# Expert loop of a hybrid encoder block: x1 kept in DRAM, four buffers for w13, halves awaited one by one

### What does this kernel compute?

```python
x = x + mixer_block(x, ...)            # y_a, y_b, y_c gated, merged, @ w_o
h = rms_norm(x, norm_ffn)
g_idx = argmax(h @ w_group + b_group)                 # 1 of 4 groups
top_logit, top_idx = top_k(exp_logits[g_idx], 2)      # 2 of its 8 experts
top_w = softmax(top_logit) * g_p
...
def expert_block(xe, e):                              # rows xe of expert e
    return (silu(xe @ w1[e]) * (xe @ w3[e])) @ w2[e]
...
y = segment_sum(yb * slot_w, slot_tok)
x = x + y
return rms_norm(x, norm_final)
```

### Which lines change?

x1 is written to DRAM (xs) before the loop and read back (x_back) at its end, 2 MB each way. The room that it held goes to half of a fourth buffer for w13, whose load (expert 3, 4 MB) is issued ahead of the loop; w2 keeps three. Half of that load, and w2 of expert 2, are issued in pieces, 4 KB a packet. TensorE waits for each half of w13 by itself. SyncE issues w13 of an expert two experts ahead of w2. The slots of an item are spread over the partitions in interleaved order. The load of the last gain (gfin) moves behind the loop, and the loop's scratch tiles move.

```diff
-        ew13 = [at(f"ew13_{b}", [P, K, 2, FF], F32, r) for b, r in enumerate((R7, R1, R0 + 16 * KB))]
+        halves = ((R7, R7 + 16 * KB), (R1, R1 + 16 * KB), (R0 + 16 * KB, R0 + 32 * KB), (R2, R4))
+        ew13 = [[at(f"ew13_{b}{h}", [P, K // 2, 2, FF], F32, halves[b][h]) for h in range(2)] for b in range(RING13)]
         ew2 = [at(f"ew2_{b}", [P, FF // P, D], F32, r) for b, r in enumerate((R3, R0, R5))]
...
-        eup = [at(f"eup{s}", [P, FF // 2], F32, R4 + 14 * KB + 1 * KB * s) for s in range(2)]
+        T_END, T_N, T_TURN, T_BUF = 0, E, E + 2, E + 2 + 2 * ITEMS
+
+        xgT = at("xgT", [P, K, 2 * SLOTS], F32, R6)
+        ey = [at(f"ey{s}", [P, FF], F32, R6 + 4 * KB + 2 * KB * s) for s in range(2)]
+        esig = [at(f"esig{s}", [P, FF // 2], F32, R6 + 8 * KB + 1 * KB * s) for s in range(2)]
+        eup = [at(f"eup{s}", [P, FF // 2], F32, R6 + 10 * KB + 1 * KB * s) for s in range(2)]
+        assert R6 + 12 * KB <= kept_from
         eact = [at(f"eact{s}", [P, FF // 2], F32, R9 + 1 * KB * s) for s in range(2)]
         eactT = [at(f"eactT{s}", [P, 2, P], F32, R9 + 2 * KB + 1 * KB * s) for s in range(2)]
-        gfin_sb = at("gfin_sb", [P, D], F32, R4)
...
+        x_back = at("x_back", [P, TT, D], F32, R7)
+        gfin_sb = at("gfin_sb", [P, D], F32, R7 + 16 * KB)
         got = [[at(f"got{k}{t}", [P, D], F32, R0 + 4 * KB * (k * TT + t)) for t in range(TT)] for k in range(2)]
...
+        xs = nc.dram_tensor("xs", [T, D], F32, kind="Internal").ap()
...
-                    sp.dma_start(ew13[b][:, k, :, :], w13[e, :, k]).then_inc(w13_ld[b], 16)
+                    sp.dma_start(ew13[b][h][:, :, :, :], w13[e, :, k]).then_inc(w13_ld[b][h], 16)
+
+            def store_x(half):
+                for t in range(TT):
+                    at_d = slice(half * D // 2, (half + 1) * D // 2)
+                    sp.dma_start(xs[t * P:(t + 1) * P, at_d], x_tok[:, t, at_d]).then_inc(S["x_stored"], 16)
 
...
+            store_x(0)
             sp.wait_ge(S["mm_done"], 2 * PEND)
             load13(2, 2)
+            sp.wait_ge(S["x1_ready"], K)
+            store_x(1)
 
             for t in range(TT):
                 sp.wait_ge(S["h2_ready"], t + 1)
                 sp.dma_start(hs[t * P:(t + 1) * P, :], h2[:, t, :]).then_inc(S["rows_stored"], 16)
-            load2(2, 2)
-
...
-            def next13(i, b):
...
-                e = RING * i + b
-
-                done = sp.value_load(tab[0:1, ds(T_END + e - RING, 1)], min_val=1, max_val=ITEMS + 1)
-
-                sp.wait_ge(w13_ld[b], 32 * i)
+            for c in range(FF // P):
+                sp.dma_start(ew2[2][:, c, :], w2[2][:, c, :]).then_inc(w2_ld[2], 16)
+            sp.wait_ge(S["x_stored"], 32 * TT)
+            for k in range(K // 2):
+                sp.dma_start(ew13[3][0][:, k, :, :], w13[3, :, k]).then_inc(w13_ld[3][0], 16)
+            sp.wait_ge(S["rows_stored"], 16 * TT)
+            load13(3, 3, 1)
+
+            def landed(turns):
+                return 16 * turns + (FIRST - 16)
+
+            def ended(e):
+                return sp.value_load(tab[0:1, ds(T_END + e, 1)], min_val=1, max_val=ITEMS + 1)
+
+            def next13(e, turn, b):
+
+                done = ended(e - RING13)
+                sp.wait_ge(w13_ld[b][0], landed(turn))
                 sp.wait_ge(S["m13_half"], done)
                 load13(e, b, 0)
+                sp.wait_ge(w13_ld[b][1], landed(turn))
                 sp.wait_ge(S["m13_done"], done)
                 load13(e, b, 1)
 
-            def next2(i, b):
-
-                e = RING * i + b
-
-                done = sp.value_load(tab[0:1, ds(T_END + e - RING, 1)], min_val=1, max_val=ITEMS + 1)
-
-                sp.wait_ge(w2_ld[b], 16 * i)
+            def next2(e, turn, b):
+
+                done = ended(e - RING)
+                sp.wait_ge(w2_ld[b], landed(turn))
                 sp.wait_ge(S["y_ps"], done)
                 load2(e, b)
 
             sp.wait_ge(S["tab_ready"], 1)
-            assert E % RING == 2
-            next13(1, 0)
-            with sp.Fori(1, E // RING) as i:
-                next13(i, 1)
-                next2(i, 0)
-                next13(i, 2)
-                next2(i, 1)
-                next13(i + 1, 0)
-                next2(i, 2)
-            next13(E // RING, 1)
-            for b in range(2):
-                next2(E // RING, b)
+            next13(4, 1, 0)
+            assert E == 2 * 12 + 8
+            with sp.Fori(0, 2) as i:
+                for b in range(12):
+                    next13(12 * i + (5 + b), 3 * i + (5 + b) // RING13, (5 + b) % RING13)
+                    next2(12 * i + (3 + b), 4 * i + (1 + b // RING), b % RING)
+            for e in (E - 3, E - 2):
+                next13(e, e // RING13, e % RING13)
+                next2(e - 2, (e - 2) // RING, (e - 2) % RING)
+            next2(E - 3, (E - 3) // RING, (E - 3) % RING)
+            next13(E - 1, (E - 1) // RING13, (E - 1) % RING13)
+            for e in (E - 2, E - 1):
+                next2(e, e // RING, e % RING)
+            sp.wait_ge(S["m13_done"], ended(E - 4))
+            for h in range(2):
+                sp.wait_ge(w13_ld[0][h], landed(E // RING13))
+            sp.dma_start(x_back[:, :, :], xs.rearrange("(t p) d -> p t d", p=P)).then_inc(S["x_back_ld"], 16)
 
...
+            pe.wait_ge(S["spread_set"], 1)
+            nc.tensor.matmul(mm[1][0][:, 0:RUN], spread[:, :], cst[:, C_SLOT:C_SLOT + RUN],
+                             start=True, stop=True).then_inc(S["slots_ps"], 1)
...
-            def up(s, w, before):
+            def up(s, w, before, turn):
 
 
                 for k in range(K):
                     for j in range(2):
                         last = nc.tensor.matmul(mm[s][0][j * SLOTS:(j + 1) * SLOTS, :], xgT[:, k, s * SLOTS:(s + 1) * SLOTS],
-                                                ew13[w][:, k, j, :], start=(k == 0), stop=(k == K - 1))
+                                                ew13[w][k // 4][:, k % 4, j, :], start=(k == 0), stop=(k == K - 1))
                     if k == K // 2 - 1:
                         last.then_inc(S["m13_half"], 1)
                         if before is not None:
                             act_T(1 - s, before)
+                        pe.wait_ge(w13_ld[w][1], turn)
                 last.then_inc(S["m13_done"], 1)
...
+            def by_buffer(buf, turn, landed, products, w=0):
+
+                if w == len(landed) - 1:
+                    pe.wait_ge(landed[w], turn)
+                    products(w)
+                    return
+                with pe.If(buf == w):
+                    pe.wait_ge(landed[w], turn)
+                    products(w)
                 with pe.Else():
-                    with pe.If(buf == 1):
-                        pe.wait_ge(landed[1], turn)
-                        products(s, 1)
...
-                buf = pe.value_load(tab[0:1, ds(n + T_BUF, 1)], min_val=0, max_val=RING - 1)
-                by_buffer(buf, turn13, w13_ld, lambda s, w: up(s, w, before), s)
+                turn = pe.value_load(tab[0:1, ds(n + (T_TURN + ITEMS), 1)], min_val=FIRST, max_val=FIRST + 16 * TURNS)
+                buf = pe.value_load(tab[0:1, ds(n + (T_BUF + ITEMS), 1)], min_val=0, max_val=RING13 - 1)
+                by_buffer(buf, turn, [w13_ld[b][0] for b in range(RING13)], lambda w: up(s, w, before, turn))
...
+            act.wait_ge(S["slots_ps"], 1)
+            act.wait_ge(S["preset_done"], 6)
+            for part, s in ((slice(0, SLOTS), 0), (slice(SLOTS, P), 1)):
+                slots = mm[1][0][part, 0:RUN].rearrange("p (i s) -> p s i", s=2)
+                A(slot_of[part, :], slots[:, s, :], ACT.Copy).then_inc(S["slots_ready"], 1)
+                A(half_of[part, :, :], slots, ACT.Copy, scale=2.0, bias=float(s)).then_inc(S["slots_ready"], 1)
             act.wait_ge(S["exp_wanted"], 1)
...
-            pool.dma_start(gfin_sb[:, :], gfin.partition_broadcast(P)).then_inc(S["gfin_ld"], 16)
...
+            for b in range(RING13):
+                for h in range(2):
+                    pool.wait_ge(w13_ld[b][h], FIRST - 16 + 16 * E // RING13)
+            pool.dma_start(gfin_sb[:, :], gfin.partition_broadcast(P)).then_inc(S["gfin_ld"], 16)
...
+            V.tensor_copy(spread[:, :].rearrange("p (s a b) -> p s a b", s=2, b=8),
+                          ident.rearrange("p (s b a) -> p s a b", s=2, b=8)).then_inc(S["spread_set"], 1)
             for part, s in ((slice(0, SLOTS), 0), (slice(SLOTS, P), 1)):
-                TS(to_128[:, part], cst[:, C_Q:C_Q + SLOTS], float(s * SLOTS), None, ALU.add).then_inc(S["preset_done"], 1)
-                slots = cst[part, C_SLOT:C_SLOT + RUN].rearrange("p (i s) -> p s i", s=2)
-                V.tensor_copy(slot_of[part, :], slots[:, s, :]).then_inc(S["preset_done"], 1)
-                TS(half_of[part, :, :], slots, 2.0, float(s), ALU.mult, ALU.add).then_inc(S["preset_done"], 1)
-            dve.wait_ge(S["preset_done"], 10)
```

(112 more changed lines are left out.)

### What did one profiled run look like?

One profiled execution on the slowest core, in us unless ns is written; L12 is line 12 of the kernel. 1 busy time (PEld: TensorE's weight loads), 2 busy tenths in 40 slices (PEclk: granted clock), 3 DMA queues, 4 the chain that ended last, 5 costly groups with the idle time before them and its releaser, 6 DMA issues.

```text
span 1189.7 us, 14578 instructions
## 1 busy us (share of the span) xinstructions
PE 1095.7 (92%) x4912; PEld 680.7 (57%) x4913; DVE 451.5 (38%) x703; ACT 287.2 (24%) x362; POOL 408.9 (34%) x382
## 2 busy tenths in 40 slices
PE   8999999999999999999999589979999977988880
PEld 5888888888788888888876333323333322322220
DVE  5999998544366135521211711001010100100005
ACT  6323332223445234423231301101111100100012
POOL 5454566456684445454341011111111101111110
PEclk9999999999999999999999689999999989999895
DMA  6222222231232142222256769999999999999945
GB/s 229 100 77 107 106 81 96 106 106 71 106 128 84 71 153 94 106 85 101 106 230 283 285 249 423 425 426 428 425 427 427 427 427 427 427 426 428 427 193 215
DMA packets 32331, 283.75 MB, mean 239 GB/s; under 512 B 6606, under 2 KB 6750, under 8 KB 12976
## 3 DMA queue, kind: packets, MB, share of 16 engines
q1 hardware_dynamic: 25280, 268.94, 55.6%
q0 software_dynamic: 6448, 12.36, 2.8%
q10 hardware_dynamic: 576, 2.10, 0.4%
HBM read 281.26 MB, written 13.63 MB: 248 GB/s over the span
## 4 chain that ended last, share of the span: by engine, by line
PE 69%; DMA 21%; issue 3%; POOL 3%; DVE 2%; ACT 1%; SPq 0%; POOLq 0%; DVEq 0%; ACTq 0%
DMA ew<-in_w 20%; PE mm L354 15%; PE mm L353 15%; PE mm L355 15%; PE mm L558 13%; PE mm L569 5%; POOL w_lo L865 2%; POOL sqv_sum L907 1%; PE tr L543 1%; PE st L472 1%; DVE x_tok L1417 1%; PE st L550 1%; DMA xt<-in_xT 1%; PE mm L393 0%; DMA got<-ys 0%
## 5 line engine op out<-in xcount | busy, mean ns | idle before, releaser
L865 POOL TENSOR_TENSOR w_lo<-w_raw,w_hi 128x512 fp32r<-128x512 f32 x216 | 281.6, 1335 | 241.0 <-ACT w_hi L635 241.0
L558 PE MATMUL mm<-ew,xgT 128*64 128x512 f32 x1152 | 278.2, 628 | 41.6 <-DMA ew<-in_w 37.6
L353 PE MATMUL mm<-h_hi,w_hi 128*128 128x512 f32 x576 | 225.4, 391 | 0.0
L354 PE MATMUL mm<-h_lo,w_hi 128*128 128x512 f32 x576 | 224.3, 389 | 0.0
L355 PE MATMUL mm<-h_hi,w_lo 128*128 128x512 f32 x576 | 224.3, 389 | 0.0
L558 PEld LDWEIGHTS mm<-ew,xgT 128*64 128x64 f32 x1152 | 81.6, 144 | 209.8 <-issue 159.1
L1406 DVE TENSOR_TENSOR eup<-mm,esig 128x256 f32<-128x256 f32 x36 | 15.3, 425 | 413.5 <-ACT esig L814 413.5
L1098 DVE SCALAR_TENSOR_TENSOR tr<-zb_pad,par,tr 128x512 f32<-128x512 f32 x232 | 154.8, 749 | 0.0
L569 PE MATMUL mm<-ew,eactT 128*64 128x512 f32 x576 | 130.8, 596 | 1.8 <-ACT eactT L819 1.0
L635 ACT ACTIVATE w_hi<-w_raw 128x2048 fp32r<-128x2048 f32 x54 | 103.2, 1912 | 111.6 <-PE mm L355 109.1
L353 PEld LDWEIGHTS mm<-h_hi,w_hi 128*128 128x128 f32 x576 | 108.1, 188 | 23.4 <-issue 0.7
(11 more groups left out here) (262 smaller groups left out, 1178.7 us busy)
## 6 DMA issues: line engine op xcount, KB each, us to landing
ew<-in_w SPq DMA_DIRECT2D x96, 2048.0 KB, 29.9
w_raw<-in_stream SPq DMA_DIRECT2D x54, 1024.0 KB, 4.8
w_raw<-in_stream SPq DMA_DIRECT2D x4, 512.0 KB, 8.7
xt<-in_xT SPq DMA_DIRECT2D x4, 512.0 KB, 8.4
x1T<-in_xT POOLq DMA_DIRECT2D x1, 2048.0 KB, 10.7
hs<-h SPq DMA_DIRECT2D x4, 512.0 KB, 5.3
got<-ys SPq DMA_DIRECT2D x4, 512.0 KB, 7.7
got<-ys ACTq DMA_DIRECT2D x4, 512.0 KB, 8.3
```

Source lines behind the costliest of these rows:

```text
L353: nc.tensor.matmul(acc[:, :], w_hi[s][:, j, k, :], hi[:, k, :], start=(k == 0), stop=False)
L354: nc.tensor.matmul(acc[:, :], w_hi[s][:, j, k, :], lo[:, k, :], start=False, stop=False)
L558: last = nc.tensor.matmul(mm[s][0][j * SLOTS:(j + 1) * SLOTS, :], xgT[:, k, s * SLOTS:(s + 1) * SLOTS], ew13[w][:, k, j, :], start=(k == 0 ...
L865: last = TTo(w_lo[s][:, :, at_k, :], w_raw[s][:, :, at_k, :], w_hi[s][:, :, at_k, :].bitcast(F32), ALU.subtract)
```

### How long did it take before?

| what | before |
|---|---|
| time, median of 3 | 1191.75 us |
| profiled execution, its own time | 1191.56 us |
| its span | 1189.7 us |
| TensorE matmul busy | 1095.7 us (92%) |
| idle of TensorE ahead of the first expert product (L558) | 41.6 us, 37.6 of it ended by DMA of the weights |
| bytes moved, DMA packets | 283.75 MB, 32331 |
| queue of the weights (q1) | 268.94 MB |
| queue of the indirect transfers (q0) | 12.36 MB, 6448 packets |
| median time from issue to landing of an expert transfer | 29.9 us |
| chain that ended last | PE 69%, DMA 21% (ew from in_w 20%) |

### Did it help?

Run time stayed within half a per cent, down by 0.37%.

The changed kernel took 1186.93 us (median of six runs, 1185.39 to 1187.78), the kernel before, beside it, 1191.65 us. The ratio is 0.9963 with a 95% interval of 0.9951 to 0.9975: faster by 4.7 us, where 14.8 us were forecast. The profiled execution took 1187.78 us, its span is 1186.0 us.

What follows compares the result with a forecast made beforehand. The prediction took the expert loop to be bound by the weights' DMA, all 16 engines taken up at 426 GB/s. Its sum was 1191.75 - 9.8 - 5 - 3 + 3 = 1177 us, range 1166 to 1186.

Steps and rivals of the forecast that it cites:

- The step that failed: At the loop's end: awaiting w13 halves singly gains 5 us, spreading rows over partitions 3 us.
- this cap: At the loop's end: TensorE was free only from 1138.3 us, which limits the gain around the last w13 wait.
- The 5 us for the halves: Last w13, awaited whole until 1142.27: its first half product (5.07 us) can run before the second half lands; 5 us gained.
- The 3 us for spreading the rows: Last w2 transfers: some DMA engines were ahead of others; spreading rows over partitions should even this out, gaining 3 us.
- The collision with the first row gather: Ahead of the loop: the first gather meets the end of the prefetch, so the loop starts 3 us later.
- The 9.8 us for 4.2 MB fewer in the loop: Fourth buffer puts 4.2 MB of w13 into the idle DMA gap before the loop; at 426 GB/s, 9.8 us less.
- The two terms of the prefetch: Around the loop's start: 9.8 us gained by moving w13 bytes ahead, 3 us given back by a later start.
- Stores and read-back of x1: Storing x1's later half takes 2.5 us of the gap and fits; reading back hides behind the last products.

### Why was the prediction wrong?

The direction was right; the size was not: 1177 us were forecast and 1186.93 measured, so a third of the forecast gain came.

**Main cause of the measured time:** the prefetch is the only gain of size, half of it is lost again where it meets the first row gather, and the rest of the change costs a little. With all of the change but the prefetch of the fourth w13 buffer the kernel took 1193.9 us, 2.6 more than the kernel before. With the prefetch, issued once the first row gather had landed, it took 1180.63 us: 13.3 us of gain. Placed as the change has it, beside the gather, it took 1186.93 us, so 6.3 us of the 13.3 are lost.

Where the time lies, in the profiled executions (us):

| kernel | TensorE's first expert product starts | from there to the end of its last | from there to the end of the span |
|---|---|---|---|
| before | 688.8 | 472.1 | 28.8 |
| changed | 694.3 | 461.3 | 30.4 |
| changed, prefetch behind the first gather | 687.6 | 461.8 | 29.3 |
| changed, no prefetch | 688.1 | 471.6 | 31.6 |

The forecast amounted to 3 us more in the first column, 17.8 less in the second (9.8 for the prefetch, 5 for the halves of w13, 3 for spreading the rows) and nothing in the third. Measured were 5.5 more, 10.8 less and 1.6 more, so 7.0 of the 11.1 us that are missing in these executions lie in the loop.

- **The step that failed: 8 us of gain at the loop's end, 5 for awaiting the halves of w13 singly and 3 for spreading the rows over the partitions.** Next to none of it came. Without the prefetch the kernel has both of these, and its loop takes 471.6 us against 472.1. The sum was also larger than the place allows: in the kernel before, TensorE waited for the last w13 from 1138.26 to 1142.27 us, and the product behind that wait was 1.4 us slower, so 5.4 us were all that could be won there. The prediction named this cap and counted 8.
- **The 5 us for the halves.** With both halves awaited together the kernel took 1187.96 us, 1.0 us more with overlapping intervals. The new order of the issues, w13 two experts ahead of w2, had already taken the waits away from w13 and put them ahead of w2: 36.6 us there without the prefetch, against 38.4 for both before, and 29.5 us in the changed kernel. With w2 one expert behind w13 again, as in the kernel before, 18.6 us of waits for w13 come back. The changed kernel's last wait is for a w2, until 1124.14 us; the last w13 product starts at 1138.44, as soon as TensorE is free. The prediction looked at the wait for the last w13 as if it stayed where it was.
- **The 3 us for spreading the rows failed most likely in the sign.** With slots in a row the kernel took 1184.27 us, 2.7 us less, and with the prefetch behind the gather as well 1178.46 against 1180.63 us. The engines were uneven as read from the trace, but the interleaving made them less even. The sixteen increments of the semaphore for the last w13 transfer lie 20.5 us apart, with slots in a row 16.4. For the last w2 they fall in two groups, eight by 1135.11 us and eight from 1144.97 to 1149.68, and the DMA share stands at 0.50 from 1140 to 1150 us; with slots in a row they are spread from 1131.90 to 1146.34, and the share falls from 0.54 to 0.29. So half of the engines still work when the others are done. The Trainium skill, "DMA: Bandwidth & Descriptors", section "The descriptor swizzle", puts, in a transfer to 128 partitions, four neighbouring partitions on one engine in turn (engine = 8 * (partition >> 6) + ((partition >> 2) & 7)). If the gathers and scatters of rows follow it, some 28 of 64 slots, an estimate from 1024 rows in 36 items, fill by the interleaving the first four partitions of each eight, which is every second engine. The two groups of eight agree with that; no run here names the engines.
- **The collision with the first row gather was foreseen and put at 3 us; it cost about 6** (6.3 us, and 5.8 with slots in a row). The gather takes 9.34 us instead of some 3.2, the first expert product starts at 694.34 instead of 688.79 us, and the loop's first load, which that product triggers, at 700.4 instead of 695.4 us. So the gap closes at its start and opens again behind: of the 60 us from 660 to 720, by the DMA share, 54.0 are used with the prefetch behind the gather (0.80 and 1.00 of 30 us each), 47.4 in the changed kernel (0.93 and 0.65), 41.7 with no prefetch (0.57 and 0.82) and 39.6 in the kernel before. From the first to the second that is 6.6 us, and the times differ by 6.3; from the first to the third 12.3, and the times differ by 13.3.
- The 9.8 us for 4.2 MB fewer in the loop came: 471.6 us without the prefetch, 461.8 with it. The times differ by more, 13.3 us; of that, some 2 us lie behind the last product and stay unexplained.
- The two terms of the prefetch together, 9.8 less 3, come out right by luck: 6.8 us were forecast and 7.0 measured (1193.9 against 1186.93), but as 13.3 less 6.3.
- Not in the sum: the new order of the issues is worth 3.1 us under the prefetch (1190.05 us with w2 one expert behind w13 again). And the end of the kernel is 1.6 us longer; the read of ys on the chain takes 6.31 us instead of 4.82. The load of the last gain, issued at 1158.1 and landed at 1162.1 us, now runs beside it; putting that load elsewhere wasn't tried, so its share is argued and not shown.
- Stores and read-back of x1: no run isolates them. All of the change but the prefetch together is 2.6 us slower than the kernel before (ratio 1.0024, 1.0013 to 1.0034), which bounds their net cost with the other pieces, gains among them.

### What carries over to other kernels?

When idle DMA time ahead of a loop is filled, look for the small transfer in that gap that starts the loop, and let the prefetch wait for it: here one wait on the first gather was worth 6.3 us. When the order of a saturated stream's loads changes, ask where the wait goes before counting it as won: without the prefetch, 37.6 us ahead of w13 became 36.6 us ahead of w2. Do not add up gains that remove the same wait. Before rows are spread over partitions to even out engines, find out which engine moves which partition, and look how far apart the engines finish a transfer, and whether the DMA share ends in a plateau.

### What was unexpected of the hardware?

A row gather of 3.2 us in a quiet queue took 9.34 us beside a prefetch, half of which was cut into packets of 4 KB; it landed at 689.10 us, 0.2 us behind the prefetch's last transfer. By the Trainium skill, "DMA: Bandwidth & Descriptors", section "Queues, rings and completion order", each DMA engine takes turns between the queues packet by packet. The first gather alone can't show that, as it landed last; a gather in the loop agrees with it: issued at 760.71 us, it landed at 771.61, ahead of a weight load issued at 749.99 that landed at 776.12. In the run with the prefetch behind the first gather the second gather took 9.9 us in its place, at no cost, since it landed at 695.23 and TensorE's next transposes start at 703.63.

DMA engines that start even end uneven. The sixteen increments of the loop's first load lie 2.0 us apart (707.28 to 709.24), those of the last w13 transfer 20.5 us. A transfer counts as landed only with the last of them: TensorE's last wait for weights ended at 1124.14 us, on a w2 whose first increment came at 1103.90 and whose sixteenth at 1124.10.
